# One reordering of VectorE in the feed-forward stages: a product operand's low part ahead of a quadrant sum

## The chip, the cores and the metric

One Trainium2 chip, one NeuronCore, one launch of the whole layer. The metric is the device time in microseconds (us); the kernel before takes 1757.47 us (median of 3 runs, 1757.39 to 1758.64). The engines are called PE (TensorE, matrix products), DVE (VectorE), ACT (ScalarE), POOL (GpSimd) and SP (SyncE, which here only issues DMAs).

## The reference, cut to what matters

The layer is a decoder block: a gated feed-forward network, a mixing part with two kinds of attention, and a second gated feed-forward network. The change touches the two feed-forward networks alone.

```python
D_MODEL, SEQ, FFN_DIM = 2048, 256, 5632

def swiglu(x, w_gate, w_up, w_down):
    return (jax.nn.silu(x @ w_gate) * (x @ w_up)) @ w_down

def reference(...):
    h = swiglu(rms_norm(x, ffn1_pre_g), ffn1_w_gate, ffn1_w_up, ffn1_w_down)
    x = x + 0.5 * rms_norm(h, ffn1_post_g)
    ...            # input projection, MLA and MoBA attention, output projection
    h = swiglu(rms_norm(x, ffn2_pre_g), ffn2_w_gate, ffn2_w_up, ffn2_w_down)
    x = x + 0.5 * rms_norm(h, ffn2_post_g)
```

## The kernel before, in words

**Split operands.** All data are float32. PE multiplies them in a faster format (fp32r), so every operand is split into a high part (the value rounded, made by ACT with a copy) and a low part (the raw value less the high part, made by DVE with a subtraction). A product takes three passes, high by high, low by high and high by low (`three_passes`, lines 2259 to 2261). So before PE can use a weight tile, the tile must land by DMA, ACT must copy it, and DVE must subtract.

**The gate and up stage.** Gate and up weights stand side by side in blocks of 512 columns (256 of gate, 256 of up); there are 22 blocks in each network. The first four are multiplied as they are. The other 18 go in nine *units* of two blocks, "near" and "far". In a unit, ten of the sixteen 128-row chunks of the input are multiplied for both blocks and both token tiles by a two-by-two block scheme with seven products in the place of eight (P1 to P7; `O_P1` and so on in the code), and the other six chunks plainly in four pieces (L_A to L_D). The scheme works on four weight *quadrants* of 128 x 2560 each, R11, R12, R21 and R22. P1 uses R11 and P3 uses R22 as they land. Other products use sums of quadrants:

- `sum3` (line 1537, DVE) writes R22 + R12 over R22; P7 uses it.
- `sum2` (line 1543, DVE) adds this to R11, in place; P6 uses it.
- On POOL, `add_quads` issues two DMAs that accumulate in the landing buffer. The first (line 881, called sum1 below) waits for `sum3` and adds the weights of R11 to the buffer of R12, for P5. The second (line 885, called sum4) waits for the low part of P6 and adds the weights of R21 to the buffer of R11, for P4.

**The order of work in a unit.** All of it is written out by hand, one program for each engine. PE: P3, P1, L_A, P7, P6, transposes of finished hidden values, L_B, P2, L_C, P5, P4, transposes, L_D; then P3 of the unit behind, and so on. DVE (function `unit`): `sum2`, low parts of P7 and P6, of L_B, a gated multiplication (L1506), low parts of L_C and P2, a start value for a bank, low parts of P5, L_D and P4, a second gated multiplication, the low part of L_A of the unit behind, two start values, and then of the unit behind P3, `sum3` and P1. ACT makes the high parts in the same order, with some copies out of the banks between them: after the high part of P1 come `keep_p3` (L1019), the high part of P7 (it waits for `sum3`), `begin_near` (L1027, it waits for PE's P1) and the high part of P6 (it waits for `sum2`).

**What a raw buffer waits for.** SP's queue loads each quadrant of the unit behind as soon as the last reader of its buffer is done. R11 is the last of the four: its load waits for the low part of P4 of the unit at hand (`load_unit`), since sum4 has left the operand of P4 in that buffer.

The operand tiles `op_hi` and `op_lo` have two halves each. P1 of one unit takes the half that P4 of the unit before used.

**Loops.** Each network has a `first_unit` (unit 1), a `unit(SECOND)`, a loop of three rounds with two units each (units 3 to 8), and a last one (unit 9). In front of unit 1, `gate_up` writes the low parts of P3 and P1 and its `sum3` in an order of its own, which the change leaves alone.

**The down stage.** `w_down` is multiplied in 32 plain pieces (of two 128-row chunks, both token tiles and half of the output columns) and 28 products of a similar scheme. PE takes piece 0, product 0, piece 1, product 1 and so on (`down_proj` on PE). At its start DVE adds up sides of the hidden values (`sum_sides`, lines 1821 to 1828), takes the low parts of piece 0's weights and hidden values (`take_both_down`, lines 1777 and 1783), and then the low part of product 0's operand (`down_operand_low`, line 1794). PE's piece 0 waits for the first pair of these, its product 0 for the last.

Of the kernel before, what the change touches and what calls it, by code (L numbers as in the profile page):

```python
# [132 lines left out]
FIRST, SECOND, LAST, TAIL = (Unit(n, n % 2 == 0) for n in (1, 2, UNITS, UNITS + 1))  # L133
# [62 lines left out]
def build_layer(nc, x, xT_in, stream, paired, gains, post_gains, rope, out):  # L196
    ctx = ExitStack()
    with ctx:  # L198
# [1282 lines left out]
        def _(dve):  # L1481
# [28 lines left out]
            def plain_low(stage, v, k):  # L1510

                turn = plain_turn(k)
                dve.wait_ge(hi_ready, made(stage, v, k))
                nc.vector.tensor_tensor(cut(w_lo, turn, PLAIN_CHUNKS, BANK), plain_raw(k),  # L1514
                                        cut(w_hi, turn, PLAIN_CHUNKS, BANK), ALU.subtract).then_inc(lo_ready, 1)
# [6 lines left out]
            def operand_low(stage, v, op):  # L1522


                if op in MADE:
                    dve.wait_ge(hi_ready, made(stage, v, op))
                else:
                    dve.wait_ge(op_hi_ready, per_unit(stage, v.u, 3, OP_COUNT[op]))
                slot = op_slot(v, op)
                nc.vector.tensor_tensor(op_lo[:, slot, :], op_raw(op), op_hi[slot][:, :], ALU.subtract)\  # L1530
                  .then_inc(lo_ready if op in MADE else op_lo_ready, 1)

            def sum3(stage, v):


                dve.wait_ge(pair_landed[R12], v.u * 16 + 16 * ffn(stage) * QUAD_LOADS)
                nc.vector.tensor_tensor(quad_raw(R22), quad_raw(R22), quad_raw(R12), ALU.add).then_inc(sum_ready, 1)
# [30 lines left out]
            def first_unit(stage):  # L1568
                v = FIRST
                sum2(stage, v)  # L1570
                operand_low(stage, v, O_P7)
                operand_low(stage, v, O_P6)
                ahead_low(stage, 1)
                ahead_low(stage, 2)
                operand_low(stage, v, O_P2)
                begin_near(stage, v)
                operand_low(stage, v, O_P5)
                ahead_low(stage, 3)
                operand_low(stage, v, O_P4)
                plain_low(stage, v, L_D)  # L1580
                begin_far(stage, v)
                multiply_hidden(stage, DENSE - 1, 2)
                operand_low(stage, SECOND, O_P3)
                plain_low(stage, SECOND, L_A)
                sum3(stage, SECOND)
                operand_low(stage, SECOND, O_P1)

            def unit(stage, v, last=False):


                behind, before = unit_behind(v), FIRST if v is SECOND else unit_before(v)
                sum2(stage, v)
                operand_low(stage, v, O_P7)
                operand_low(stage, v, O_P6)
                plain_low(stage, v, L_B)
                multiply_hidden(stage, near_block(before), near_bank(before))
                plain_low(stage, v, L_C)
                operand_low(stage, v, O_P2)
                begin_near(stage, v)
                operand_low(stage, v, O_P5)  # L1600
                plain_low(stage, v, L_D)
                operand_low(stage, v, O_P4)
                multiply_hidden(stage, far_block(before), FAR_BANK)
                plain_low(stage, behind, L_A)
                begin_far(stage, v)
                if not last:
                    operand_low(stage, behind, O_P3)
                    sum3(stage, behind)
                    operand_low(stage, behind, O_P1)

            def spread_rs(stage):

# [173 lines left out]
            def take_both_down(stage, n):  # L1786
                take_low_down(down_piece_of(stage, n))
                hid_low_down(stage, down_piece_of(stage, n), n)

            def down_operand_low(stage, n):  # L1790

                op = D_ORDER[n % len(D_ORDER)]
                dve.wait_ge(down_hi_ready, down_step(stage, n))
                nc.vector.tensor_tensor(op_split_at(1), down_raw(op), op_split_at(0), ALU.subtract)\  # L1794
                  .then_inc(down_lo_ready, 1)
# [20 lines left out]
            def sum_sides(stage, group):  # L1816


                hid_at, to = hid_pairs(group), side_sums(group)
                step = 3 * (D_GROUPS * down(stage) + group)  # L1820
                nc.vector.tensor_tensor(to[:, S3, :, :], hid_at[:, :, 0, 0, :], hid_at[:, :, 0, 1, :], ALU.subtract)
                nc.vector.tensor_tensor(to[:, S1, :, :], hid_at[:, :, 0, 1, :], hid_at[:, :, 1, 1, :], ALU.add)\
                  .then_inc(side_summed, 1)
                dve.wait_ge(side_summed, step + 1)
                nc.vector.tensor_tensor(to[:, S2, :, :], to[:, S1, :, :], hid_at[:, :, 0, 0, :], ALU.subtract)\
                  .then_inc(side_summed, 1)
                dve.wait_ge(side_summed, step + 2)
                nc.vector.tensor_tensor(to[:, S4, :, :], hid_at[:, :, 1, 0, :], to[:, S2, :, :], ALU.subtract)\
                  .then_inc(side_summed, 1)
# [66 lines left out]
            def down_proj(gu_stage, stage, sums_before, gain_loads):  # L1896


                dve.wait_ge(piece_used, used(gu_stage, LAST, O_P5))
                sum_sides(stage, 0)  # L1900
                take_both_down(stage, 0)
                down_operand_low(stage, 0)
                multiply_hidden(gu_stage, N_FB - 1, FAR_BANK)
                side_low(stage, 0, SIDE_A11)
                take_both_down(stage, 1)
                side_low(stage, 0, SIDE_SUMS)
                for n in range(1, D_STEPS + 1):
                    half, i = (n - 1) // D_HALF, (n - 1) % D_HALF
                    ahead = HALF * half + i + 2
                    pc = down_piece_of(stage, ahead)  # L1910
                    last = stage == DOWN2 and ahead == DP - 1
                    if not last:
                        take_low_down(pc)
                    if i == D_HALF - 1 and not last:
                        hid_low_down(stage, pc, ahead)
                    if i == D_HALF - 1 and half == 0:
                        side_low(stage, D_GROUPS // 2, SIDE_A11)
                    if n < D_STEPS:
                        down_operand_low(stage, n)
                    if i == D_HALF - 2:  # L1920
                        end_second(stage, half)
                    if i < D_HALF - 1:
                        hid_low_down(stage, pc, ahead)
                    if i == D_HALF - 2:
                        if stage == DOWN2 and half:
                            take_low_last(down_piece_of(DOWN2, DP - 1))
                        end_third(stage, half)
                    group, op = down_group(n), D_ORDER[n % len(D_ORDER)]
                    if n == D_STEPS:
                        pass  # L1930
                    elif op == O_P1:
                        side_low(stage, group, SIDE_SUMS)
                    elif op == O_P3:
                        down_sum3(stage, group)
                        side_low(stage, group, SIDE_REST)
                    elif op == O_P2:
                        down_sum1()
                    elif op == O_P7:
                        down_sum2(stage, group)
                    elif op == O_P5:  # L1940
                        down_sum4(stage, group)
                    elif op == O_P6:
                        if group % 2:
                            end_first(stage, half)
                        if group < D_GROUPS - 1:
                            sum_sides(stage, group + 1)
                    elif op == O_P4 and group % 2 == 0:
                        side_low(stage, group + 1, SIDE_A11)
                    if n == D_HALF:
                        take_both_down(stage, HALF)  # L1950
                        dve.wait_ge(gain_row_landed, 16 * gain_loads)
                        for t in range(TILES):
                            scale_down(0, sums_before, t)
                        take_both_down(stage, HALF + 1)
# [895 lines left out]
```

## Time and profile before

| | |
|---|---|
| median of 3 runs | 1757.47 us (1757.39 to 1758.64) |
| the profiled execution, its own time | 1757.39 us |
| its span, first to last instruction | 1755.7 us |
| outside the span | 1.7 us |
| PE busy | 1733.3 us, 99% of the span |
| PE weight load (overlaps PE) | 1438.4 us, 82% |
| DVE busy | 1381.0 us, 79% |
| ACT busy | 1006.3 us, 57% |
| POOL busy | 75.2 us, 4% |
| DMA | 395 MB, mean 225 GB/s |
| mean granted clock of PE | 0.997 |

How to read it: the share of busy time says that PE has work almost always, and that it has some 22 us without. It does not say what would happen if a step on another engine came later. In the gate and up stages (about 80 to 468 us and 1120 to 1510 us of the span) DVE is busy eight to nine tenths of a unit, and so are the DMA engines.

### The profile page before, as it was taken

The numbers are of one execution on the slowest core, as the hardware profiler recorded it, in microseconds if no ns is written. First come the engines' busy times: TensorE is split into PE (matmuls) and PEld (weight loads), VectorE is DVE, ScalarE is ACT, GpSimd is POOL, SyncE is SP. The second block draws the span as 40 slices with busy tenths as digits, with TensorE's granted clock in tenths as the row PEclk, the third lists the DMA queues.
The fourth block names the chain that finished last, engine by engine and source line by source line (L and its number), as shares of the span: only waits on it lengthen the run. The fifth ranks groups of instructions, "written<-read, shape, count | busy, mean of one in ns | idle before, by whom it ended". The sixth has DMA issues, their size and how long they took to land. (4 is left out here: it accounts for less than half of the span.)

```text
span 1755.7 us, 20689 instructions
## 1 busy us (share of the span) xinstructions
PE 1733.3 (99%) x7938; PEld 1438.4 (82%) x7938; DVE 1381.0 (79%) x1174; ACT 1006.3 (57%) x947; POOL 75.2 (4%) x95
## 2 busy tenths in 40 slices
PE   9999999999999999999999999999999999999998
PEld 8887888888888888888888878878888888888886
DVE  7878888888688887665578558868888888788887
ACT  6656666666555654543348446646666666555563
POOL 1000000000000000010000000000000000000000
PEclk9999999999999999999999999999999999999999
DMA  8868888888766464365541546868888887666553
GB/s 336 310 206 257 264 264 255 277 255 239 272 226 225 179 215 180 137 222 190 174 162 50 191 169 244 295 202 252 260 265 267 267 280 247 222 227 238 177 188 115
DMA packets 70186, 395.11 MB, mean 225 GB/s; under 512 B 6368, under 2 KB 6624, under 8 KB 41696
## 3 DMA queue, kind: packets, MB, share of 16 engines
q1 hardware_dynamic: 59888, 344.77, 51.9%
q0 software_dynamic: 10080, 49.29, 15.2%
q8 instruction: 50, 0.82, 0.2%
q14 instruction: 24, 0.20, 0.0%
q10 hardware_dynamic: 144, 0.04, 0.0%
HBM read 389.88 MB, written 4.19 MB: 224 GB/s over the span
## 5 line engine op out<-in xcount | busy, mean ns | idle before, releaser
L1530 DVE TENSOR_TENSOR op_lo<-quads,op_hi 128x2560 fp32r<-128x2560 f32 x126 | 355.8, 2823 | 77.9 <-ACT op_hi L1008 77.8
L2259 PE MATMUL banks<-w_hi,act_hi 128*128 128x512 f32 (+1 forms) x1008 | 395.9, 393 | 1.1 <-DVE act_lo L1495 0.5
L2261 PE MATMUL banks<-w_hi,act_lo 128*128 128x512 f32 (+1 forms) x1008 | 390.7, 388 | 0.0
L2260 PE MATMUL banks<-w_lo,act_hi 128*128 128x512 f32 (+1 forms) x1008 | 390.2, 387 | 0.0
L1008 ACT ACTIVATE op_hi<-quads 128x2560 fp32r<-128x2560 f32 x126 | 295.3, 2344 | 87.4 <-DMA quads<-in_paired 59.0
L2482 PE MATMUL banks<-w_hi,hid_split 128*128 128x512 f32 x992 | 275.2, 390 | 1.6 <-DVE hid_split L1783 1.6
L1484 DVE TENSOR_TENSOR w_lo<-raw,w_hi 128x2048 fp32r<-128x2048 f32 (+3 forms) x75 | 162.2, 2162 | 130.1 <-ACT w_hi L924 130.1
L924 ACT ACTIVATE w_hi<-raw 128x2048 fp32r<-128x2048 f32 (+3 forms) x75 | 135.9, 1813 | 204.5 <-PE banks L2261 199.4
L2259 PEld LDWEIGHTS banks<-w_hi,act_hi 128*128 128x128 f32 x1008 | 189.6, 188 | 39.4 <-DVE w_lo L1484 1.9
L1177 ACT ACTIVATE w_hi<-raw 128x2048 fp32r<-128x2048 f32 x63 | 120.8, 1918 | 175.4 <-PE banks L2482 174.2
L2261 PEld LDWEIGHTS banks<-w_hi,act_lo 128*128 128x128 f32 x1008 | 189.3, 188 | 39.0
L2482 PEld LDWEIGHTS banks<-w_hi,hid_split 128*128 128x128 f32 x992 | 185.9, 188 | 41.7 <-DVE hid_split L1783 3.3
L2260 PEld LDWEIGHTS banks<-w_lo,act_hi 128*128 128x128 f32 x1008 | 189.8, 188 | 36.7
L1777 DVE TENSOR_TENSOR w_lo<-raw,w_hi 128x2048 fp32r<-128x2048 f32 x63 | 144.4, 2292 | 63.3 <-ACT w_hi L1177 63.2
L2482 PE MATMUL banks<-w_lo,hid_split 128*128 128x512 f32 x496 | 152.7, 389 | 0.0
L2259 PE MATMUL banks<-op_hi,pair_hi 128*128 128x512 f32 x360 | 140.2, 390 | 0.0
L2261 PE MATMUL banks<-op_hi,pair_lo 128*128 128x512 f32 x360 | 140.1, 389 | 0.0
L2260 PE MATMUL banks<-op_lo,pair_hi 128*128 128x512 f32 x360 | 140.1, 389 | 0.0
L2482 PEld LDWEIGHTS banks<-w_lo,hid_split 128*128 128x128 f32 x496 | 93.1, 188 | 19.4
L1514 DVE TENSOR_TENSOR w_lo<-raw,w_hi 128x1536 fp32r<-128x1536 f32 x36 | 63.2, 1755 | 48.1 <-ACT w_hi L975 48.1
L1794 DVE TENSOR_TENSOR op_split<-raw,op_split 128x1536 fp32r<-128x1536 f32 x56 | 98.1, 1751 | 0.0
L975 ACT ACTIVATE w_hi<-raw 128x1536 fp32r<-128x1536 f32 x36 | 53.4, 1483 | 67.0 <-DMA raw<-in_weights 53.7
(221 smaller groups left out, 2507.3 us busy)
## 6 DMA issues: line engine op xcount, KB each, us to landing
raw<-in_weights SPq DMA_DIRECT2D x131, 1024.0 KB, 4.8
quads<-in_paired SPq DMA_DIRECT2D x72, 1280.0 KB, 8.2
quads<-in_paired POOLq DMA_DIRECT2D x36, 1280.0 KB, 10.4
raw<-in_weights SPq DMA_DIRECT2D x40, 768.0 KB, 8.6
w_tail<-in_weights SPq DMA_DIRECT2D x36, 768.0 KB, 7.1
raw<-in_paired SPq DMA_DIRECT2D x32, 768.0 KB, 5.6
ahead<-in_weights SPq DMA_DIRECT2D x8, 1024.0 KB, 10.2
rows<-in_x SPq DMA_DIRECT2D x4, 1024.0 KB, 11.0
```

The lines of the kernel that those rows point to most:

```text
L924: nc.scalar.activation(w_hi[:, pc.split, 0:width], raw[:, pc.slot, 0:width], ACT.Copy)\
L1008: nc.scalar.activation(op_hi[op_slot(v, op)][:, :], op_raw(op), ACT.Copy)\
L1177: nc.scalar.activation(w_hi[:, pc.split, :], raw[:, pc.slot, :], ACT.Copy).then_inc(hi_ready, 1)
L1484: nc.vector.tensor_tensor(w_lo[:, pc.split, 0:width], raw[:, pc.slot, 0:width], w_hi[:, pc.split, 0:width], ALU.subtract).then_inc(lo_read ...
L1514: nc.vector.tensor_tensor(cut(w_lo, turn, PLAIN_CHUNKS, BANK), plain_raw(k), cut(w_hi, turn, PLAIN_CHUNKS, BANK), ALU.subtract).then_inc(l ...
L1530: nc.vector.tensor_tensor(op_lo[:, slot, :], op_raw(op), op_hi[slot][:, :], ALU.subtract)\
L1777: nc.vector.tensor_tensor(w_lo[:, pc.split, :], raw[:, pc.slot, :], w_hi[:, pc.split, :], ALU.subtract).then_inc(lo_ready, 1)
L1794: nc.vector.tensor_tensor(op_split_at(1), down_raw(op), op_split_at(0), ALU.subtract)\
L2259: nc.tensor.matmul(out_ap, hi, rhs_hi, start=start, stop=False, skip_group_check=chain)
L2260: nc.tensor.matmul(out_ap, hi, rhs_lo, start=False, stop=False, skip_group_check=chain)
L2261: return nc.tensor.matmul(out_ap, lo, rhs_hi, start=False, stop=stop, skip_group_check=chain)
L2482: mm = nc.tensor.matmul(banks[:, b + k, :], lhs, rhs[:, j, quarter(k)], start=n % HALF == 0 and j == 0 and lhs is hi and rhs is rhs_hi, st ...
```

## The change

Nothing is added or removed. Two kinds of place change the order of DVE's instructions. On the other four engines the program is the same, instruction for instruction.

```diff
@@ first_unit, DVE
                 operand_low(stage, SECOND, O_P3)
                 plain_low(stage, SECOND, L_A)
+                operand_low(stage, SECOND, O_P1)
                 sum3(stage, SECOND)
-                operand_low(stage, SECOND, O_P1)
@@ unit, DVE
                 if not last:
                     operand_low(stage, behind, O_P3)
+                    operand_low(stage, behind, O_P1)
                     sum3(stage, behind)
-                    operand_low(stage, behind, O_P1)
@@ down_proj, DVE
                 dve.wait_ge(piece_used, used(gu_stage, LAST, O_P5))
                 sum_sides(stage, 0)
+                down_operand_low(stage, 0)
                 take_both_down(stage, 0)
-                down_operand_low(stage, 0)
                 multiply_hidden(gu_stage, N_FB - 1, FAR_BANK)
```

DVE's instructions at the end of the first unit of a loop round (there are such places for units 2 to 9 of each network). `op_lo<-quads` with `op_hi0` is the low part of P3 here, the one with `op_hi1` that of P1, and `quads<-quads` at line 1537 is `sum3`; the next one, at line 1543, is `sum2` of the unit that begins:

```order
 L1528 ISA
 L1530 TENSOR_TENSOR op_lo<-quads,op_hi0 128x2560
+L1528 REGISTER_ALU
+L1530 TENSOR_TENSOR op_lo<-quads,op_hi1 128x2560
 L1536 REGISTER_ALU
 L1537 TENSOR_TENSOR quads<-quads 128x2560
-L1528 REGISTER_ALU
-L1530 TENSOR_TENSOR op_lo<-quads,op_hi1 128x2560
 L1542 ISA
 L1543 TENSOR_TENSOR quads<-quads 128x2560
```

The low part of P1 has moved up by one instruction, and with it `sum3` has moved to behind it, next to `sum2`.

DVE's instructions at the start of the down stage, behind the sums of the sides. `op_split` is the operand of product 0, `w_lo` and `hid_split` are those of piece 0:

```order
 L1825 TENSOR_TENSOR sums_early<-sums_early,hidT 128x384
 L1828 TENSOR_TENSOR sums_early<-hidT,sums_early 128x384
-L1777 TENSOR_TENSOR w_lo<-raw,w_hi 128x2048
-L1783 TENSOR_TENSOR hid_split<-hidT,hid_split 128x512
-L1794 TENSOR_TENSOR op_split<-raw,op_split 128x1536
+L1794 TENSOR_TENSOR op_split<-raw,op_split 128x1536
+L1777 TENSOR_TENSOR w_lo<-raw,w_hi 128x2048
+L1783 TENSOR_TENSOR hid_split<-hidT,hid_split 128x512
 L1506 SCALAR_TENSOR_TENSOR hid<-banks,rs,silu 128x256 x2
```

The two subtractions of piece 0 now stand behind that of product 0. What follows them is in its old place.

## Rows read from the trace of the kernel before

**Rows 1.** PE's waits: engine line, waited for; us in total, times, longest.
```profile
PE banks L2259 <- DVE op_lo L1530: 4.9, 4, 1.9
PE banks L2482 <- DVE hid_split L1783: 1.6, 4, 0.6
```

**Rows 2.** Timeline at unit 2, first network: start, us, engine line op, names [idle before].
```profile
125.63 2.34 ACT L1008 ACTIVATE op_hi<-quads 128x2560 fp32r<-128x2560 f32 x1
...
127.45 2.82 DVE L1537 TENSOR_TENSOR quads<-quads 128x2560 f32<-128x2560 f32 x1
...
130.19 2.81 DVE L1530 TENSOR_TENSOR op_lo<-quads,op_hi 128x2560 fp32r<-128x2560 f32 x1
...
133.06 0.50 PE L2259 MATMUL banks<-op_hi,a_hi 128*128 128x512 f32 x1 [1.87 <-DVE op_lo L1530]
```

**Rows 3.** Timeline of PE at unit 2, second network: P1's first matmul, L_A's first.
```profile
1173.80 0.50 PE L2259 MATMUL banks<-op_hi,a_hi 128*128 128x512 f32 x1 [1.87 <-DVE op_lo L1530]
...
1178.93 0.40 PE L2259 MATMUL banks<-w_hi,act_hi 128*128 128x512 f32 x1
```

**Rows 4.** Timeline from unit 7 to P1 of unit 8, first network.
```profile
331.44 2.83 DVE L1530 TENSOR_TENSOR op_lo<-quads,op_hi 128x2560 fp32r<-128x2560 f32 x1 [0.44 <-ACT op_hi L1008]
334.18 2.82 DVE L1537 TENSOR_TENSOR quads<-quads 128x2560 f32<-128x2560 f32 x1
334.22 2.35 ACT L1008 ACTIVATE op_hi<-quads 128x2560 fp32r<-128x2560 f32 x1 [2.82 <-DMA quads<-in_paired]
...
336.92 2.82 DVE L1530 TENSOR_TENSOR op_lo<-quads,op_hi 128x2560 fp32r<-128x2560 f32 x1
337.73 1.20 POOL L881 DMA_DIRECT2D quads<-in_paired  x1 [27.23 <-DVE quads L1537]
...
340.21 0.39 PE L2259 MATMUL banks<-op_hi,a_hi 128*128 128x512 f32 x1
...
346.77 2.83 DVE L1530 TENSOR_TENSOR op_lo<-quads,op_hi 128x2560 fp32r<-128x2560 f32 x1 [0.57 <-ACT op_hi L1008]
...
375.46 2.35 ACT L1008 ACTIVATE op_hi<-quads 128x2560 fp32r<-128x2560 f32 x1 [2.96 <-DMA quads<-in_paired]
...
381.30 0.39 PE L2259 MATMUL banks<-op_hi,a_hi 128*128 128x512 f32 x1
```

**Rows 5.** Windows: stretch, its us, busy us per engine, PEclk, DMA share, GB/s.
```profile
334.22:335.60 1.38, 1.38 (x8) 1.15 (x7) 1.38 (x2) 1.38 (x1) 0.00 (x0) 1.00 1.02 396
335.60:339.10 3.50, 3.50 (x18) 2.88 (x17) 3.50 (x2) 1.44 (x2) 1.20 (x1) 1.00 0.00 1
340.21:381.30 41.09, 41.09 (x187) 34.01 (x185) 35.48 (x21) 26.29 (x20) 2.41 (x2) 1.00 0.87 268
...
132.00:144.30 12.30, 11.24 (x50) 9.31 (x51) 10.97 (x6) 8.63 (x8) 1.21 (x1) 1.00 0.88 209
...
145.10:169.10 24.00, 24.00 (x112) 19.85 (x111) 19.77 (x13) 13.30 (x9) 0.00 (x0) 1.00 1.01 347
...
1173.80:1177.30 3.50, 3.50 (x9) 2.81 (x10) 3.50 (x2) 1.14 (x1) 0.00 (x0) 0.56 0.88 176
```

**Rows 6.** Timeline: high part of P1 of unit 3, PE's P1 of unit 9.
```profile
169.15 2.35 ACT L1008 ACTIVATE op_hi<-quads 128x2560 fp32r<-128x2560 f32 x1 [3.62 <-DMA quads<-in_paired]
...
422.39 0.39 PE L2259 MATMUL banks<-op_hi,a_hi 128*128 128x512 f32 x1
```

**Rows 7.** Timeline at the start of the down stage, first network.
```profile
470.52 2.29 DVE L1777 TENSOR_TENSOR w_lo<-raw,w_hi 128x2048 fp32r<-128x2048 f32 x1
472.73 0.68 DVE L1783 TENSOR_TENSOR hid_split<-hidT,hid_split 128x512 fp32r<-128x512 f32 x1
473.33 1.75 DVE L1794 TENSOR_TENSOR op_split<-raw,op_split 128x1536 fp32r<-128x1536 f32 x1
473.47 0.73 PE L2482 MATMUL banks<-w_hi,hid_split 128*128 128x512 f32 x2 [0.50 <-DVE hid_split L1783]
475.00 0.87 DVE L1506 SCALAR_TENSOR_TENSOR hid<-banks,rs,silu 128x256 f32<-128x256 f32 x2
```

## The prediction, made before the changed kernel ran

> **What bounds the kernel now.** I read the page's table of engines first: PE is busy for 99% of the span, so a change can win at most the few places where PE waits. PE's waits come next [rows 1]. Four matmuls wait 4.9 us in all for an operand's low part (line 1530), and four wait 1.6 us for the hidden values of a down piece. The timeline says which they are. Two of the four are P1 of unit 2, one in each network, 1.87 us each [rows 2, 3]; the rest, 1.2 us, is in unit 5 of each. The first ones are what the reordering goes for. In unit 2 the high part of P1 is ready at 125.63 + 2.34 = 127.97, but DVE works on `sum3` until 130.27 and only then makes the low part [rows 2].
>
> The third thing to read is the ordinary unit, because there the new order holds eight times per network. In unit 7 [rows 4] DVE ends the low part of P3 at 334.27, but P1's high part has only just started, at 334.22, since ACT waited 2.82 us for R11 to land; it ends at 336.57. Today DVE fills just that gap with `sum3` (334.18 to 337.00). P1's low part then ends at 339.74, and PE wants it at 340.21: 0.47 us to spare. The last view is the DMA share by window [rows 5]. R11 lands at the very end of a full stretch (1.02 until 335.60). Then the DMA engines have nothing until sum1's bytes start at 339.10, 2.1 us after `sum3` ended. Over the whole unit of 41.09 us (P1 to P1) they are busy for a share of 0.87, 35.7 us. So PE bounds the kernel, but a chain through DVE and the DMA engines runs just behind it.
>
> **The change, part by part.**
>
> *Unit 2, twice.* `sum3` goes behind P1's low part. That part can start at 128.0 and end at 130.8, so PE's wait of 1.87 us goes: up to 3.7 us for both networks. In the second network there is more to it: the granted clock is 0.56 in the 3.5 us after that wait [rows 5], and P1 takes 1178.93 - 1173.80 = 5.13 us, where 15 matmuls at 41.09 us / 187 = 0.22 us make some 3.4 us. So another 1.6 us hang on that wait.
>
> What the Trainium skill says on this, in a sentence of its own: "TensorE: Matmul & The Clock Gate", section "The HAM clock gate", has an idle array fall to half clock. The trace agrees in the second network (0.56) and not in the first, where a wait of the same 1.87 us is followed by a clock of 1.00 (the window from 132.00) [rows 5].
>
> *Units 3 to 9.* Here the low part of P1 cannot come earlier by more than `sum3`'s overhang, 337.00 - 336.57, since it waits for ACT, and ACT for R11. Taking it first leaves DVE idle for 2.3 us and puts `sum3` behind R11's landing, where today it stands before it. From the start of P1's high part (time 0, R11 has landed), with durations of rows 4:
> - P1's low part starts at 2.39;
> - `sum3` starts at 2.39 + 2.74 = 5.13 and ends at 7.95;
> - POOL issues sum1 0.73 later, and its bytes start 1.37 after that (337.73 to 339.10): 10.05;
> - the DMA work of a unit is 35.7 us, of which 1.4 come after R11 has landed (334.22 to 335.60): 34.3 of it lie between sum1's start and the next landing of R11. 10.05 + 34.3 = 44.4 us.
>
> The sum supposes that the DMA engines have no idle time left inside the chain. Two facts speak for it. Today they are at 1.01 for the 24 us before R11 lands (145.10 to 169.10) [rows 5], so that work put off is not made up there. And the small gaps (35.7 us of work in 41.09, less the 3.5 us before sum1, leaves 1.9 us) are all before that stretch and get filled by the late sum1, which starts some 5 us later than now. The loads themselves wait for steps of the same unit, so none can slip ahead of it: R22 waits for the low part of P7, sum4 for that of P6, R11 for that of P4, which needs sum4.
>
> So a unit takes 44.4 us for this chain, and PE needs 41.09. PE then waits about 3.3 us at each P1. The start: in unit 2, `sum3` ends at about 133.6 in the place of 130.27, 3.3 us later. Sum1 and R22 are 0.88 x 12.3 = 10.8 us of DMA work [rows 5]; begun at 135.4 they end at 146.2, where today the full stretch begins at 145.1. So R11 of unit 3 lands 1.1 us later, at 170.25 in the place of 169.15 [rows 6], and of the 1.87 us won nothing is left by unit 3. Six more rounds of 44.4 us put the high part of P1 of unit 9 at 436.65, and PE's P1 2.39 + 2.82 + 0.1 later, at 441.95, where it stands at 422.39 now: **+19.6 us** for the first network.
>
> The second network has the same program and the same rhythm. Its P1 of unit 2 today includes the 1.6 us at half clock, which the chain does not have: **+18.0 us**. Behind P1 of unit 9, P7 comes late as well. Its low part ends three starts of 2.74 and one duration of 2.83 behind the start of P1's, 11.05 us; PE wants it after 2.9 us and 33 matmuls of 0.22, at 10.2. This is 0.8 us, and I add 0.4 for P4, whose sum4 starts late: **+2.4 us** for both. Nothing follows that catches up, since PE is busy behind it.
>
> *Start of the down stage, twice.* Behind the sums of sides DVE is free at 470.52. Today it begins the two subtractions for piece 0 there, and PE starts at 473.47 after a wait of 0.50 [rows 7]. With product 0's operand ahead of them they come 475.00 - 473.33 = 1.67 us later (the step from its start to the next instruction), and PE has nothing else: product 0 stands behind piece 0 in its queue, and the operand that is ready early isn't wanted before piece 0's 24 matmuls of 0.22 are through, near 479. What comes behind the three starts when it does now, at 475.00. **+3.3 us** for both, and PE's wait becomes 2.2 us.
>
> *Sum.* 19.6 + 18.0 + 2.4 + 3.3 = 43.3 us. The profiled execution took 1757.39 us, which is within 0.1 us of the median of the runs; 1757.39 + 43.3 = 1800.7, so **1801 us**. The wins at unit 2 are in these numbers.
>
> **The bounds of the unknown.** What the trace doesn't show is how long transfers take when sum1 is moved into the company of R22's load and sum4. The lower end is that each lands as long after its issue as now. Then the chain is of instructions: P1's low part, `sum3`, `sum2`, P7's low part, P6's low part are four starts of 2.74 (10.96 us, now 9.85), then 346.77 to 375.46 = 28.69 to the next high part of P1, and 2.39 [rows 4]: 42.04 us, 0.95 over PE's time. Seven such steps, less the 1.9 us won at unit 2 (3.5 in the second network), make 4.8 + 3.2; with 2.4 and 3.3, +13.7. I take the upper value, since the DMA share of 1.01 over 24 us is the nearest row: a full resource gives a late start no shorter flight.
>
> **Rivals.**
> - *The chain of instructions alone*, landings as today: 1757.4 + 13.7 = 1771 us. For it: while one queue accumulates alone the bytes are few (209 GB/s against 347 [rows 5]), which could mean that overlapping helps. Against: the busy share is at 1 in both.
> - *The clock.* A wait of 2 to 3 us at P1 of each unit can drop PE's clock, for 1.6 us each time [rows 3, 5]. Inside the units this is hidden, since the chain and not PE ends last there by 3.3 us. It isn't hidden after P1 of unit 9 and at the start of the down stage: four places, 6.4 us, 1807 us. [...]
> - *Faster, the other side.* The delayed `sum3` hurts nobody, and the waits at unit 2 go: -3.7 - 1.6 + 3.3 = -2.0, 1755.4 us. It decides itself at one point: the chain must come to 41.1 us or less per unit, so sum1's five late microseconds must be swallowed before R11 is loaded. For it: sum1's result is not used before P5, late in the unit. Against: the 1.9 us of gaps, and the spare 0.47 us at P1.
> - *About no change.* The units cost what unit 2 wins and the down stage loses.
>
> **Chances.** The forecast (1790 to 1805) 0.62; the chain of instructions alone, or something between it and the forecast, 0.19; the clock on top 0.12; faster 0.04; about no change 0.03. A measurement of this kernel can tell 0.2%, 3.5 us, from no change. Faster 0.04, same 0.03, slower 0.93. The range takes in the chain of instructions below, and the clock with a chain somewhat longer than I sum (half a microsecond in each of 14 units is 7 us) above: 1768 to 1816 us.
>
> **What would show it.** The wait of P1 of unit 2 gone in both networks, and the second network's dip of the clock with it. From unit 3 or 4 on, a wait of about 3 us of PE for line 1530 in each unit, 40 us in all, with P1 to P1 at 44 us in the place of 41.1. DVE idle ahead of P1's low part, for ACT, 2 to 3 us in each. The DMA engines idle for 8.6 us (3.5 today and 5.1 of shift) between R11's landing and sum1, and full for the rest. PE's wait at the start of the down stage 2.2 us. The forecast is wrong if P1 to P1 stays under 42 us, or if the wait at P1 is under 1 us: then the DMA engines had room that the share doesn't show.

## The result, and the profile after

The changed kernel takes 1798.8 us (median of 4 runs, 1797.9 to 1802.3) where the one before takes 1757.4: a ratio of 1.024, with a 95% interval of 1.022 to 1.026. That is 41.4 us slower. The forecast was 1801 us.

| | before | after |
|---|---|---|
| the profiled execution, its span | 1755.7 us | 1796.0 us |
| PE busy | 1733.3 us (99%) | 1746.8 us (97%) |
| DVE busy | 1381.0 us (79%) | 1376.9 us (77%) |
| ACT busy | 1006.3 us (57%) | 1005.2 us (56%) |
| PE's wait for the low part of an operand (line 1530) | 4.9 us, 4 times | 27.5 us, 44 times |
| PE's wait for a piece of the down stage | 1.6 us | 4.7 us |
| DVE's idle time ahead of line 1530, for ACT | 77.9 us | 143.1 us |

PE's waits after, to be read beside [rows 1]:

```profile
PE banks L2259 <- DVE op_lo L1530: 27.5, 44, 1.8
PE banks L2482 <- DVE hid_split L1783: 4.7, 4, 2.1
```

The wait that the change went for is gone. This is unit 2 of the first network after the change (the timeline: start, us, engine, line and operation), which answers to [rows 2]:

```profile
127.95 2.83 DVE L1530 TENSOR_TENSOR op_lo<-quads,op_hi 128x2560 fp32r<-128x2560 f32 x1 [0.40 <-ACT op_hi L1008]
130.70 2.82 DVE L1537 TENSOR_TENSOR quads<-quads 128x2560 f32<-128x2560 f32 x1
131.06 0.39 PE L2259 MATMUL banks<-op_hi,a_hi 128*128 128x512 f32 x1
```

P1's low part comes straight behind ACT, and PE starts P1 at 131.06 without a wait, 2.0 us earlier than before. And this is the ordinary unit, number 7 of the first network up to P1 of unit 8, which answers to [rows 4]:

```profile
345.40 2.35 ACT L1008 ACTIVATE op_hi<-quads 128x2560 fp32r<-128x2560 f32 x1 [4.82 <-DMA quads<-in_paired]
347.78 2.83 DVE L1530 TENSOR_TENSOR op_lo<-quads,op_hi 128x2560 fp32r<-128x2560 f32 x1 [2.74 <-ACT op_hi L1008]
350.52 2.82 DVE L1537 TENSOR_TENSOR quads<-quads 128x2560 f32<-128x2560 f32 x1
350.74 0.49 PE L2259 MATMUL banks<-op_hi,a_hi 128*128 128x512 f32 x1 [0.48 <-DVE op_lo L1530]
354.07 1.20 POOL L881 DMA_DIRECT2D quads<-in_paired  x1 [32.17 <-DVE quads L1537]
356.12 5.55 DVE L1530 TENSOR_TENSOR op_lo<-quads,op_hi 128x2560 fp32r<-128x2560 f32 x2
358.99 0.50 PE L2259 MATMUL banks<-op_hi,pair_hi 128*128 128x512 f32 x1 [0.48 <-DVE op_lo L1530]
364.73 1.22 POOL L885 DMA_DIRECT2D quads<-in_paired  x1 [9.46 <-issue]
376.48 2.35 ACT L1008 ACTIVATE op_hi<-quads 128x2560 fp32r<-128x2560 f32 x1 [4.26 <-DMA quads<-in_paired]
381.74 0.50 PE L2259 MATMUL banks<-op_hi,act_hi 128*128 128x512 f32 x1 [0.17 <-DVE op_lo L1530]
381.89 0.33 SPq L658 DMA_DIRECT2D quads<-in_paired  x1
388.45 2.35 ACT L1008 ACTIVATE op_hi<-quads 128x2560 fp32r<-128x2560 f32 x1 [4.50 <-DMA quads<-in_paired]
393.70 0.50 PE L2259 MATMUL banks<-op_hi,a_hi 128*128 128x512 f32 x1 [0.30 <-DVE op_lo L1530]
```

Follow it as a loop. R11 lands (345.40), P1's high part and low part follow, then `sum3`, then POOL issues sum1 at 354.07: 8.67 us behind R11's landing, where it was 3.51 before (334.22 to 337.73). POOL issues sum4 at 364.73. It lands at 376.48, P4's two parts take until SP loads R11 of the next unit at 381.89, and this lands at 388.45. In all 8.67 + 10.66 + 11.75 + 5.41 + 6.56 = 43.05 us from landing to landing, and P1 to P1 takes 42.96, where PE alone needs 41.09. DVE stands idle for 2.74 us ahead of P1's low part, in the gap that `sum3` used to fill.

The same loop before, in the unit of [rows 4], needs three more rows (POOL issues sum4, it lands, SP loads R11):

```profile
350.37 1.22 POOL L885 DMA_DIRECT2D quads<-in_paired  x1 [11.45 <-DVE op_lo L1530]
...
362.94 2.35 ACT L1008 ACTIVATE op_hi<-quads 128x2560 fp32r<-128x2560 f32 x1 [0.92 <-DMA quads<-in_paired]
...
368.35 0.33 SPq L658 DMA_DIRECT2D quads<-in_paired  x1
```

Its links are 3.51 + 12.64 + 12.57 + 5.41 + 7.11 = 41.24 us. So the first link grew by 5.16 us, and the others gave back 3.35 of it: sum4 follows sum1 1.98 us closer, and the two flights are 0.82 and 0.55 us shorter.

The steps from P1 to P1 of the units 2 to 9 are 44.1, 44.1, 44.7, 43.4, 43.4, 43.0 and 43.1 us in the first network, and 44.3, 45.1, 44.1, 43.3, 43.2, 43.0 and 43.7 in the second.

Windows of the changed kernel (the stretch, its us, busy us of PE, PEld, DVE, ACT and POOL, then PE's clock, DMA share and GB/s), beside [rows 5]:

```profile
346.80:355.90 9.10, 8.62 (x39) 6.81 (x38) 8.08 (x3) 4.63 (x5) 1.20 (x1) 1.00 0.00 0
355.90:388.45 32.55, 31.89 (x143) 25.74 (x142) 27.14 (x18) 20.19 (x17) 1.22 (x1) 1.00 1.03 324
350.74:393.70 42.96, 42.01 (x185) 33.77 (x185) 35.14 (x21) 26.03 (x21) 2.41 (x2) 1.00 0.80 256
493.00:496.50 3.50, 3.50 (x10) 2.75 (x9) 3.50 (x3) 1.65 (x2) 0.00 (x0) 0.52 0.99 417
```

The DMA engines move nothing for 9.1 us (3.5 before) and are then full until R11 has landed. The last line is the clock behind the longer wait at the start of the down stage.

**Where the 40.3 us between the two spans lie.** In the first network 14.4 us between P1 of unit 1 and P1 of unit 9 (422.39 to 436.75, with the start of both alike), and 14.0 in the second. From P1 of unit 9 to the start of the down stage 2.3 and 2.1. PE's wait at the down stage, 0.50 and 0.61 before and 2.12 now, 3.1 for both. Behind each of these waits PE runs at half clock for a while, 1.6 us each. Another 1.2 us lie near 729, where the clock stays low for longer than before behind the same wait of 1.72 us. The sum is 40.3.

### The profile page after: what moved, and what is told of

Read it like the earlier page. It is cut to its first block and busy times, and to the rows that moved or that the text cites. A ratio compares the mean times of both kernels' runs of the same rounds, so it can differ in the third digit from the quotient of the medians.

```text
span 1796.0 us, 20689 instructions
## 1 busy us (share of the span) xinstructions
PE 1746.8 (97%) x7938; PEld 1436.7 (80%) x7938; DVE 1376.9 (77%) x1174; ACT 1005.2 (56%) x947; POOL 75.8 (4%) x95
## 5 line engine op out<-in xcount | busy, mean ns | idle before, releaser
L1530 DVE TENSOR_TENSOR op_lo<-quads,op_hi 128x2560 fp32r<-128x2560 f32 x126 | 354.0, 2820 | 143.1 <-ACT op_hi L1008 143.1
L2259 PEld LDWEIGHTS banks<-op_hi,pair_hi 128*128 128x128 f32 x360 | 67.5, 188 | 28.4 <-DVE op_lo L1530 14.8
L1197 ACT ACTIVATE op_split<-raw 128x1536 fp32r<-128x1536 f32 x56 | 83.5, 1491 | 4.3 <-PE banks L2261 1.1
```

Of the source, the lines that this page charges most:

```text
L1197: nc.scalar.activation(op_split_at(0), down_raw(op), ACT.Copy).then_inc(down_hi_ready, 1)
L2259: nc.tensor.matmul(out_ap, hi, rhs_hi, start=start, stop=False, skip_group_check=chain)
```

## The experiments

**The order in the units alone.**

```diff
--- the changed kernel
-                down_operand_low(stage, 0)
                 take_both_down(stage, 0)
+                down_operand_low(stage, 0)
```

> The changed kernel with the start of the down stage put back in its old order; the order in the units stays changed. By my theory (a chain through the landing of R11, sum3, the accumulating transfers and the next R11 makes a unit 43 to 44.7 us long in the place of 41.1) nearly all of the loss stays: P1 of unit 9 of the first network at about 436.8 as in the changed kernel, +14.4 us in each network and some 2 us behind it, in all +33 to +36 us, 1791 to 1793 us. By the rival that the down stage does the harm and the units mostly recover behind it, under +20 us.

Measured: 1796.5 us (1791.5 to 1800.5, 4 runs), a ratio of 1.021, interval 1.019 to 1.023: +37 us, a little more than expected. The units do the harm. The runs spread over 9 us, and the profiled one is the slowest of them. In it one step of each network is 51 us instead of 44 (P1 of unit 4 to that of unit 5 in the first, unit 5 to unit 6 in the second). In the first network sum4 of unit 4 took 16.7 us to land, PE waited 5.7 us, and its clock was at 0.5 for the 6 us after. Why that transfer took so long stays open. The other steps are near those of the changed kernel, but not equal: the two in front of the last take 42.5 to 42.7 us where they took 43.0 to 43.4. So with one and the same order in the units a step differs by up to 1 us between two executions (44.05 and 45.10 from unit 3 of the second network), and the single runs below have to be read with that in mind.

**The order at the start of the down stage alone.**

```diff
--- the kernel before
                 sum_sides(stage, 0)
+                down_operand_low(stage, 0)
                 take_both_down(stage, 0)
-                down_operand_low(stage, 0)
```

> The kernel before with only the low part of product 0's operand moved ahead of piece 0's in the down stage. By my sum 1.67 us for each network, +3.3 us, 1760.8 us. The changed kernel's records show the clock at 0.50 for some 3 us right behind PE's wait of 2.12 us there; if that comes with the wait, each place costs 1.6 us more, +6.6 us in all, 1764 us, and windows behind the wait show 0.5.

Measured: 1762.6 us (7 runs), a ratio of 1.0026, interval 1.0015 to 1.0036, +2.6 to +6.3 us. The two parts add up: 2.1% and 0.26% beside 2.4% for both. In its profiled execution PE's piece 0 comes 1.6 and 1.5 us later behind P1 of unit 9 than before, and the clock stays at 1.00 behind both waits; its span is 3.7 us longer. In the changed kernel's execution both waits, of the same length, were followed by half clock. So the wait costs 1.6 us for certain and 1.6 more in some executions.

**Unit 2 alone.**

```diff
--- the kernel before, first_unit
                 plain_low(stage, SECOND, L_A)
+                operand_low(stage, SECOND, O_P1)
                 sum3(stage, SECOND)
-                operand_low(stage, SECOND, O_P1)
```

> The kernel before with only unit 2's order changed (P1's low part ahead of sum3 in first_unit); units 3 to 9 and the down stage as before. By my theory PE's wait of 1.87 us at P1 of unit 2 goes in both networks, and R11 of unit 3 lands about 1 us later than before in the first network, so that little is left by unit 3 there; in the second the wait and the clock's dip (1.6 us) go. From unit 6 on the old order has 0.47 us to spare and can't catch up more than that. I expect -1 to -3 us, 1754.5 to 1756.5. By the rival that each late sum3 costs by itself what it costs in a unit of the loop (2 to 3 us each time), no gain or up to +2 us.

Measured: 1758.0 us (12 runs), a ratio of 1.0004, interval 0.9996 to 1.0013. My expectation missed and the rival's held. The timeline of PE, P1 of unit 2 and of unit 3 in the first network:

```profile
131.09 0.39 PE L2259 MATMUL banks<-op_hi,a_hi 128*128 128x512 f32 x1
...
175.34 0.49 PE L2259 MATMUL banks<-op_hi,a_hi 128*128 128x512 f32 x1 [1.70 <-DVE op_lo L1530]
```

P1 of unit 3 in the kernel before:

```profile
174.49 0.49 PE L2259 MATMUL banks<-op_hi,a_hi 128*128 128x512 f32 x1
```

Unit 2 begins P1 2.0 us earlier, and unit 3 begins it 0.85 us later than before. One late `sum3` costs 2.8 us one unit on, as much as a unit of the changed kernel. In the second network of this execution the wait at unit 2 and the clock's dip behind it are gone, and unit 9 comes 1.25 us earlier behind P1 of unit 1 than before; in the first it comes 0.72 us later. The two nearly cancel.

**Less to transfer: the plain pieces.** The plain pieces of the units in the loop load a third of their columns.

```diff
--- the changed kernel, load_plain
+                if not isinstance(v.u, int):
+                    sp.dma_start(plain_raw(k)[:, 0:1, :], stream[bass.ds(row, 1), :, 0:BANK]
+                                 .rearrange("o p (c n) -> (o p) c n", c=1))\
+                      .then_inc(plain_landed[plain_turn(k)], 16)
+                    return
```

> The changed kernel, where the plain pieces L_A to L_D of the units inside the loop load only their first 512 of 1536 columns per partition (the rest of the buffers keeps older data, so the output differs). This takes 4 x 512 KB, 2.1 MB, some 4.8 us at 440 GB/s, from the 34 us of transfers that a unit has between sum1's start and R11's landing. By the theory that the DMA engines' work is what makes the chain long (each transfer lands when the engines have done the work ahead of it) a unit falls from 43.0 to 43.5 us to what PE and the instructions ask, 41.3 to 42.2. By the rival that the chain is of instructions and fixed flights (POOL's second issue 10 us behind its first, 11.7 us from there to sum4's landing, 6.6 us for R11) a unit stays at 43 us.

Measured: 1791.7 us (one run), 6 us below the changed kernel's profiled run. Unit 7 takes 42.81 us with the DMA share down to 0.71:

```profile
351.57:394.38 42.81, 41.73 (x186) 33.86 (x185) 35.45 (x21) 26.22 (x20) 2.41 (x2) 1.00 0.71 208
```

The links of the loop are 8.67, 10.64, 12.40, 5.41 and 5.46 us in this order. Only R11's own flight got shorter, 5.46 for 6.56; sum4 takes as long to land as ever. With a fifth of the bytes gone (2.1 of 11 MB) this is 42.58 us from landing to landing, 0.5 less, and 0.15 less from P1 to P1. The other steps lie between 41.1 and 44.3 us, but for one of 48.4 and one of 46.2, each with a stretch of half clock, and behind the second of these the last two units take 41.09: there the five links sum to 41.25 and 41.44 us, with sum4 landing after 11.17 and 11.30. So the links vary from unit to unit with the same bytes to move, and why sum4's flight does is not shown. In unit 7 the theory that all the work ahead must be done first, wherever it stands, does not hold; one execution can't refute it for the others.

**A larger descriptor scratch.** After the change POOL issues sum4 9.8 to 10.8 us behind sum1 in each of units 2 to 9, and in some of them the row names "issue" as what it waited for (364.73 above). Before, the distance was 12.4 to 14.0 us, and the low part of P6 released it each time.

```diff
--- the changed kernel
-SCRATCH = 1024
-ALIGN_PAD = 896
+SCRATCH = 1792
+ALIGN_PAD = 128
```

> The changed kernel with 1792 bytes of descriptor scratch for POOL's transfers in the place of 1024. In the changed kernel POOL issues sum4 9.9 to 10.7 us behind sum1 in every unit, and later than the low part of P6 asks (at 364.73 where P6's low part ended at 361.67); before it was 12 to 13 us behind sum1 and 0.8 us behind P6's low part. Theory R (sum4's issue waits until sum1's descriptors are out of the ring): with the larger ring sum4 is issued 0.8 us behind P6's low part, about 8 us behind sum1, and units of 43.0 become 41.1 to 42. Theory W (the engines' work): issue may be earlier, but sum4 lands when it did, and units stay at 43. Theory S (the issue waits for something else, or the ring holds no more than one such transfer even so): the spacing stays at 10 us.

Measured: 1787.6 us (one run). POOL, and the landing of sum4, in unit 7:

```profile
352.08 1.19 POOL L881 DMA_DIRECT2D quads<-in_paired  x1 [33.25 <-DVE quads L1537]
...
360.46 1.22 POOL L885 DMA_DIRECT2D quads<-in_paired  x1 [7.20 <-DVE op_lo L1530]
...
374.01 2.35 ACT L1008 ACTIVATE op_hi<-quads 128x2560 fp32r<-128x2560 f32 x1 [0.78 <-DMA quads<-in_paired]
```

The distance is 8.4 us, P6's low part is the releaser, and sum4 flies for 13.55 us in the place of 11.75. R11's flight is 7.09 us for 6.56, and the unit takes 42.97 us for 42.96. The first half of theory R is right (the scratch held the issue back, in all units), and the second half is not: the issue is earlier by 2.3 us, and no step is below 42.6 us, where it asked for 41.1 to 42. The whole is 10 us below the changed kernel's profiled run. Some 5.8 us of that lie in the 14 steps, which are between 0.2 us longer and 1.3 shorter, 0.4 shorter on average. Steps of one order differ by as much between two executions, as seen above. With one execution the rest stays open.

**The same scratch with unit 2 alone, and with the kernel before.**

> Unit 2's order alone changed (as in the run before), with the larger descriptor scratch of 1792 bytes. With the scratch as it was this gave no change (1.0004), since P1 of unit 3 stood 0.85 us later than before although P1 of unit 2 was 2.0 us earlier. Theory R: sum4 of unit 2 is issued up to 2 us earlier, P1 of unit 3 comes about 1 to 2 us earlier than before, and the kernel gains 1 to 3 us (1755 to 1756.5). Theories W and S: no change.

> The kernel before with the larger descriptor scratch of 1792 bytes alone, the control of the two others: sum4 there is issued 0.8 us behind P6's low part already, so every theory expects no change, within 0.1%.

Measured: 1757.9 us, ratio 0.9995 (0.9986 to 1.0004), and 1757.3 us, ratio 0.9994 (0.9985 to 1.0003), 11 runs each. Neither can be told from no change, as theory W and S had it. In the first network sum4 of unit 2 is issued at 142.66 in the place of 144.24, yet P1 of unit 3 comes only 0.46 us earlier behind P1 of unit 2 (43.79 for 44.25).

**Half of sum1.**

```diff
--- the changed kernel, add_quads
-                nc.gpsimd.dma_start(quad_raw(R12), paired[bass.ds(quad_row(stage, v, R11), 1), :, :]
+                nc.gpsimd.dma_start(quad_raw(R12)[:, 0:OPERAND // 2],
+                                    paired[bass.ds(quad_row(stage, v, R11), 1), :, 0:OPERAND // 2]
```

> The changed kernel, where sum1 accumulates only the first half of the columns (so the output differs): 128 rows of 5 KB in the place of 256, about 3.4 us less of transfer per unit. Sum1's own landing is not waited for in the chain (P5 has time). Theory R: POOL can issue sum4 about 5 us behind sum1, so P6's low part becomes its releaser again, 0.8 us behind it, as before the change: about 2.3 us off the chain, and units of 43.0 come to 41.1 to 41.5. Theory S or a fixed flight of the chain: the spacing stays at 10 us and units at 42.5 to 43. Theory W: 3.4 us less work, also 41.1 to 41.5, but then the unit with narrow plain loads should have shown it, and it stayed at 42.4 to 42.8.

Measured: 1777.6 us (one run), 20 us below the changed kernel's. The units from 5 on take 42.1 to 42.4 us. Sum4 goes out 8.4 us behind sum1, and the links in unit 7 are 8.66, 8.43, 12.62, 5.41 and 7.05. This is less gain than theory R expected (41.1 to 41.5) and a little more than theory S (42.5 to 43). The issue came as theory R said; the flights, 12.62 and 7.05 for 11.75 and 6.56, took back 1.36 of the 2.23 us.

**Both cuts together.**

> The changed kernel with both cuts of transfers: sum1 accumulates half the columns, and the plain pieces of the units in the loop load a third of theirs (the output differs). With half of sum1 alone a unit took 42.1 to 42.4 us, of which sum1's issue 8.66 behind R11's landing, sum4's 8.4 behind that, its flight 12.6, P4's parts 5.4 and R11's flight 7.05. If transfers still lengthen that, R11's flight (5.3 to 5.5 with narrow loads) and sum4's shrink, and a unit falls to what PE needs, 41.1 to 41.4, with waits only of P7. If what is left is the chain of instructions with fixed flights, as in my lower bound of 42.04, it stays at 42.0 to 42.4.

Measured: 1761.3 us (one run). This is unit 7:

```profile
338.87:379.96 41.09, 41.09 (x186) 34.01 (x185) 35.67 (x21) 26.29 (x20) 2.11 (x2) 1.00 0.69 201
```

From unit 4 on every unit takes 41.08 or 41.09 us, what PE needs, and PE doesn't wait in them. `sum3` stands just where the change put it, and costs nothing in these units. R11 lands here for units 4 and 5 (line 1013 is line 1008 of the other kernels):

```profile
209.11 2.35 ACT L1013 ACTIVATE op_hi<-quads 128x2560 fp32r<-128x2560 f32 x1 [2.30 <-DMA quads<-in_paired]
...
249.34 2.35 ACT L1013 ACTIVATE op_hi<-quads 128x2560 fp32r<-128x2560 f32 x1 [1.45 <-DMA quads<-in_paired]
```

The links of this turn are 8.67, 8.32, 12.33, 5.36 and 5.55 us, 40.23 in all, less than PE's 41.09, so PE sets the pace. In the changed kernel the same turn has 8.66, 9.95, 12.64, 5.38 and 7.98 us, 44.61 in all. So my lower bound, a chain of instructions with fixed flights at 42.04, falls too. Two links got shorter, each by the cut that had shortened it alone: the distance from sum1 to sum4, and R11's flight. The link of sum4's flight hardly changed. The late `sum3` costs what the rest of its loop takes beyond PE's time, and it took both cuts to bring every turn below that.

**A version that beats both.** L_A is wanted behind P1, so its low part can stand behind both, and `sum3` needs not be late.

```diff
--- the kernel before, first_unit
                 operand_low(stage, SECOND, O_P3)
-                plain_low(stage, SECOND, L_A)
                 sum3(stage, SECOND)
                 operand_low(stage, SECOND, O_P1)
+                plain_low(stage, SECOND, L_A)
```

> The kernel before with one other order of DVE in first_unit: sum3 and P1's low part of unit 2 both ahead of the low part of L_A (1.67 us), which PE wants only behind P1. So P1's low part ends 1.67 us earlier and sum3 is not late but 1.67 us early. By the theory that what undid the gain at unit 2 was the late sum3, the gain stays this time: P1 of unit 2 at 131.4 (133.06 before), P1 of unit 3 about 1 to 1.6 us earlier than before in both networks, the clock's dip in the second network likely gone (1.6 us), and the kernel 2 to 5 us faster, 1752.5 to 1755.5 for 1757.5. By the rival that R11's landing in unit 3 is fixed by the transfers' work whatever unit 2 does, P1 of unit 3 stays at 174.5 and nothing is gained in the first network, 1.6 us at most in the second.

Measured: 1754.35 us (11 runs) for 1758.3, a ratio of 0.9979, interval 0.9970 to 0.9988: faster by 4 us, a fifth of a per cent and clear of the interval. Its timeline at unit 2, and P1 of unit 3:

```profile
125.47 2.82 DVE L1537 TENSOR_TENSOR quads<-quads 128x2560 f32<-128x2560 f32 x1
...
128.21 2.82 DVE L1530 TENSOR_TENSOR op_lo<-quads,op_hi 128x2560 fp32r<-128x2560 f32 x1
...
131.08 0.50 PE L2259 MATMUL banks<-op_hi,a_hi 128*128 128x512 f32 x1 [0.20 <-DVE op_lo L1530]
...
173.60 0.49 PE L2259 MATMUL banks<-op_hi,a_hi 128*128 128x512 f32 x1 [1.14 <-DVE op_lo L1530]
```

`sum3` is 2.0 us earlier than before instead of 3.3 later, and P1 is in time. This time about half of the gain stays: P1 of unit 2 is 1.98 us earlier, and P1 of unit 3 stands at 173.60, where it stood at 174.49 before and at 175.34 with the late `sum3`. Counted from P1 of unit 1, unit 9 comes 0.65 us earlier in the first network and 2.74 in the second, where the dip of the clock behind P1 is gone as well.

## Why the prediction was right, and where its steps missed

The direction, the loop and the place of the loss were right. The closeness of the sum (43.3 us for 40.3) is in part luck, as its terms missed to both sides.

*Unit 2.* Right in both networks: the wait of 1.87 us and the dip of the clock in the second are gone, and `sum3` ends at 133.5, forecast 133.6. That nothing of it is left by unit 3 also held in the first network: P1 there was forecast at 175.6 and stands at 175.16.

*Units 3 to 9.* The loop and its direction were right. Sum1's bytes start 10.5 us behind R11's landing (345.40 to 355.90), forecast 10.05, and the DMA engines then are full until R11 lands again (1.03). The missed term is the length of this full stretch: I took 34.3 us and it is 32.55, so a unit takes 43.0 to 45.1 us and not 44.4 in each. I had taken the engines' 35.7 us of work in a unit as fixed. With the same 11.0 MB the changed unit shows 0.80 x 42.96 = 34.4. Over six units in each network that is 19.6 + 18.0 forecast against 14.4 + 14.0 measured. My reason for the term missed as well, in part. I read a full share as work that must be done whatever it is. Taking a fifth of the bytes away changed the ordinary unit by 0.15 us (its loop by 0.5), and half of sum1, whose landing nobody waits for in the loop, by 0.9; only both together freed every unit from the fourth on. A better picture of the loop is its five links. By them my lower bound can be carried over to what was measured. It has 3.60 us from the start of P6's low part to sum4's issue (346.77 to 350.37), and unit 7 of the changed kernel has 5.88 (358.85 to 364.73), since the scratch holds the issue back; the flights are 1.37 us shorter: 42.04 + 2.28 - 1.37 = 42.95, for 43.05. The hold of the issue is a term that the prediction did not have. The row against the lower bound was misread as well: "the busy share is at 1 in both" is 0.88 and 1.01 in [rows 5], and the first of these stretches holds the load of R22 beside sum1. From 358.00 to 360.00 of the changed kernel, where sum1 is under way, the share is 1.06 at 215 GB/s, and from 364.00 to 366.00, with plain loads, 0.99 at 422. A share near 1 stands for very different amounts of data.

*Where PE waits.* The step "about 3 us of PE's wait at each P1, 40 us in all" missed. PE's rows show 27.5 us in 44 waits of 1.8 us at most, and at P1 of units 6 to 9 only 0.2 to 0.5 us. One of the prediction's own signs of being wrong, a wait at P1 under 1 us, came true with that, while the other, P1 to P1 under 42 us, did not: the loss was there, but not all of it at P1. A unit loses its time in three places: P1, P7 and P4, as P7's low part stands behind one more subtraction and P4's behind sum4. I had P7 and P4 only in the tail term of unit 9, at 2.4 us for both networks, and this measured 4.4.

*The rows of waits say too little.* In unit 7 they give 0.48, 0.17 and 0.30 us at P7, P4 and P1, 0.95 in all, and the step is 42.96 - 41.09 = 1.87 us too long. PE's busy time grew by the difference (42.01 for 41.09) with the same matmuls. A matmul ends 0.39 us after its start in the trace while the next one starts 0.225 after it, so the idle time counts from an end that lies 0.17 us behind the next possible start; and the first matmul after a wait is followed at 0.33, 0.1 later than usual. That makes some 0.27 us for each wait. PE's added busy time over the whole is 1746.8 - 1733.3 = 13.5 us: an estimate of 10.8 for the 40 waits more than before, and 2.8 for the clock (3.2 behind the down stage's waits and 1.2 near 729, less the 1.6 at unit 2).

*The start of the down stage.* Forecast 1.67 us each, measured 1.6 and 1.5.

*The clock.* The rival that put half clock on top came true in part. Of the four places that it named, the two at the start of the down stage show it, 1.6 us each. At the other two, P1 of unit 9, the wait was 0.2 and 0.4 us and not 2 to 3, and the clock stayed at 1.00. The Trainium skill ("TensorE: Matmul & The Clock Gate", section "The HAM clock gate") has an idle array fall to half clock. The traces show that level, but not behind every wait of the same length: 2.12 us led to 0.52 in the changed kernel, and the same wait to 1.00 in the run with the down stage alone.

*The sum.* 43.3 us forecast and 40.3 measured between the spans. The units were 9.2 us too high; the tail (2.0), the clock behind the down stage's waits (3.2) and the 1.2 us near 729 were missing or too low. The sum is nearer than its terms are, which is luck. The rival of the other side, that a late `sum3` hurts nobody, had its point of decision right: a loop of 41.1 us or less. In the kernels run here it took two cuts of the transfers to bring that about in every unit from the fourth on.

## What to carry to other kernels

Before an instruction goes ahead of another, ask what the second one releases: here `sum3` filled a gap in which DVE waits anyway and started a 1.3 MB transfer, and pushing it behind a load's landing closed a loop from load to load. Count such a loop once around, landing to landing, against the bounding engine's time for a unit: two microseconds over it come back in every turn. If an operand is needed sooner, move up the ones that nobody waits for behind it, as L_A's low part was here, and leave the one that starts a transfer where it is.

## What the runs showed of the hardware that I had not expected

- POOL's second accumulating transfer was held back until 9.8 to 10.8 us after the first with 1024 bytes of descriptor scratch, and went out after 8.2 to 8.6 us, as soon as its semaphore let it, with 1792. In unit 7 it made no difference to the time (42.97 and 42.96 us), since the transfer then took 1.8 us longer to land; over all units the steps were 0.4 us shorter on average in one execution, which is within what executions differ by.
- A wait of PE of 2.1 us at the same place was followed by half clock in one execution (0.52 over 3.5 us, 1.6 us lost) and by full clock in another; in a third, with the narrow plain pieces, the first network's kept the clock at 1.00 and the second's did not (0.55 over 3.5 us).
- A share of DMA time near 1 did not mean that bytes taken away shorten what is behind: in unit 7, with 2.1 MB less, the share fell from 0.80 to 0.71 and the unit from 42.96 to 42.81 us.
- The DMA engines' busy share was 1.06 while sum1 moved 215 GB/s, and 0.99 while plain loads moved 422.
